# Weight loads of three stages issued ahead of the barrier in front of the stage

## The chip, the cores and the metric

The kernel runs on the eight cores of one Trainium2 chip. Each core does its own share of the work, with no traffic between cores. The metric is the device time of one execution in microseconds (us), which is that of the slowest core.

## The reference

One decoder layer (width 2048) is computed for four prompts of 2048 tokens and 32 samples of 4 new tokens. Each core takes half a prompt (1024 tokens) and four samples (16 tokens), 1040 columns in all. What matters here:

```python
z = rms_norm(x, g_mix) @ w_in                     # 2048 x 10752
u = (z[..., :1024] + b) * sigmoid(z[..., 1024:2048] + b2)      # GLU
q, k, v = rope(...), rope(...), z[...]            # windowed attention -> o_att
conv_out = silu(layer_norm(depthwise_conv31(u))) @ w_pw + b_pw
attn_out = o_att @ w_o_att
x = x + (sigmoid(z[..., O4:O5]) * conv_out + sigmoid(z[..., O5:]) * attn_out) @ w_out
hf = rms_norm(x, g_ffn)
x = x + (silu(hf @ w_gate) * (hf @ w_up)) @ w_down
y = rms_norm(x, g_final)
```

## The kernel before

The program is one long straight list of instructions for each engine. A small scheduler class, `Sched`, writes it: `op` appends a compute instruction, `dma` a transfer, and both derive semaphore waits from string keys that stand for buffers (reads wait for the last writer; writes wait for the last writer and all readers). Each engine runs its list in order. SP issues the plain transfers, POOL (GpSimd) issues nothing but the weight loads, which convert float32 in HBM to bfloat16 in SBUF. Each of the two queues has eight semaphores used in turn, so a transfer also waits for the one eight places before it. `barrier` makes all five engines wait for everything recorded so far, with the semaphores of all transfers among it.

The stages, each ended by a barrier except the last ones:

- A1: key, query and value projections and attention, block by block (up to 740 us); A2: the samples' attention over the caches (up to 957 us).
- A3, norm: ten pieces of the input (eight tiles of 128 rows, 16 sample rows, 30 halo rows) are loaded by SP (`a3_ld`, two buffers in turn), normalised on ACT and DVE, and transposed by TensorE (PE) into `hT`. A barrier follows.
- A3, GLU and convolution: four passes `ph` over 256 columns of each half of the GLU weights. `glu_load(ph)` loads two pieces of 1 MB (bfloat16 size) into half `ph % 2` of the weight buffers W0 and W1; `glu_load(0)` and `glu_load(1)` stand directly behind the barrier. A pass makes two channel blocks `n`, each with 96 matmuls of up to 357 columns for the GLU and 93 for the convolution. A barrier follows.
- Layer norm over the channels (float32 matmuls with a matrix of ones, ACT and DVE work), 75 us, then a barrier.
- A4, gates and mixing: eight passes `jh` over 256 columns. `a4_load(jh)` issues four loads into half `jh % 2`: `wgc` and `wga` (1 MB each, W0 and W1), `w2a` (0.5 MB) and `w2b` (0.25 MB, both W2). A pass has six groups of 16 + 16 + 8 + 4 matmuls of 346 or 347 columns. A barrier follows.
- A5, out-projection: SP loads the residual input `xacc` (eight tiles of 1 MB, one of 16 rows, then the 1 MB gain vector `gbc`). Four passes `j` over 512 columns of `w_out`, each 2 MB, alternate between W0 and W1 (`wload`). A pass has nine tiles of 16 matmuls of 512 columns; each tile ends in one DVE addition of a PSUM bank into `xacc`, with four PSUM banks in turn. Then comes a norm and transposes (`norm_tile`, `transposes`), and the feed-forward stage with `wload` for `w_gate` and `w_up`, without a barrier.

All instructions are recorded at two lines of the helper class: L118 is every compute instruction and L135 every transfer, so the rows below are told apart by engine, tile and time. L92 is a wait.

Of the kernel before, what the change touches and what calls it, by code (L numbers as in the profile page):

```python
# [9 lines left out]
ALU = mybir.AluOpType  # L10
# [165 lines left out]
def v3(ap, a):  # L176
    return ap.rearrange("p (a b) -> p a b", a=a)
# [18 lines left out]
def build_program(stop_after=None, debug=()):  # L196
    nc = bass.Bass("TRN2", target_bir_lowering=False)

    def din(name, shape):
        return nc.dram_tensor(name, list(shape), F32, kind="ExternalInput").ap()  # L200
# [37 lines left out]
    with contextlib.ExitStack() as st:  # L238
        S = Sched(nc, st)
        ARENA_WORDS = 51456  # L240
        arena = st.enter_context(nc.sbuf_tensor("arena", [128, ARENA_WORDS], F32))
        PS = [st.enter_context(nc.psum_tensor("ps%d" % i, [128, 512], F32)) for i in range(8)]
        PSK = [('ps', i) for i in range(8)]
# [43 lines left out]
        W = []  # L287
# [3 lines left out]
        WK = ['W0', 'W1', 'W2']  # L291

        def vcol(row):
            return vecT[:, row:row + 1]
# [41 lines left out]

        def wload(wi, src2d, kc, ncols):
            dst = W[wi][:, 0:kc * ncols].rearrange("p (k n) -> p k n", k=kc)
            S.dma('pool', dst, src2d.rearrange("(k p) n -> p k n", p=128), writes=[WK[wi]])
            return dst  # L340

        def norm_tile(src, src_key, hb, hb_key, np_=128):
# [307 lines left out]
        for g in range(3):  # L650
            qbn = qbn2[g % 2]
            qk = 'qbn%d' % (g % 2)
            for i in range(4):
                bk = i % 2
# [102 lines left out]
        for c in range(8):  # L757
            bk = 4 + (c // 4)
            S.op('pe', lambda e, c=c, bk=bk: e.transpose(out=PS[bk][:, (c % 4) * 120:(c % 4) * 120 + 120], in_=straw[:, c * 128:(c + 1) * 128], identity=identf[0:120, 0:120]),
                 ['xb3_1', 'identf'], [PSK[bk]])  # L760
        for hh in range(2):
            S.op('act', lambda e, hh=hh: e.copy(out=stT[:, 4 * hh:4 * hh + 4, :], in_=v3(PS[4 + hh][:, 0:480], 4)), [PSK[4 + hh]], ['stT'])
        hb3 = [hblk3, ab(LN_BASE + 1856, 1024)]

        def a3_src(t):
# [36 lines left out]
        ubb = [ab(o, 528), ab(o + 528, 528)]; o += 1056  # L802
        ucb = [v3(ab(o, 68), 4), v3(ab(o + 68, 68), 4)]; o += 136
        assert o <= OB + 26624
        def glu_views(hh):
            wa_ = W[0][:, 4096 * hh:4096 * (hh + 1)].rearrange("p (k n) -> p k n", k=16)
            wb_ = W[1][:, 4096 * hh:4096 * (hh + 1)].rearrange("p (k n) -> p k n", k=16)
            return wa_, wb_

        def glu_load(ph):  # L810
            hh = ph % 2
            wa_, wb_ = glu_views(hh)
            S.dma('pool', wa_, w_in[:, 256 * ph:256 * (ph + 1)].rearrange("(k p) n -> p k n", p=128), writes=['W0h%d' % hh])
            S.dma('pool', wb_, w_in[:, 1024 + 256 * ph:1024 + 256 * (ph + 1)].rearrange("(k p) n -> p k n", p=128), writes=['W1h%d' % hh])

        glu_load(0)
        for ph in range(4):
            if ph + 1 < 4:
                glu_load(ph + 1)
            gh = ph % 2  # L820
            wa, wbb = glu_views(gh)
            for n4 in range(2):
                n = 2 * ph + n4
# [5 lines left out]
                                                      in1=mkap(vecT[:, R_WDW + n:R_WDW + n + 1], [[8, 31], [0, 128]]), op=ALU.mult),  # L829
                     ['identb', 'vecT'], [dkey_])  # L830
                S.op('act', lambda e: e.copy(out=ucb[ui][:, :, 0:30], in_=stT[:, n, :].rearrange("p (s r) -> p s r", r=30)), ['stT'], [uckey])
                for ti, (c0, nc_) in enumerate(TG3):
# [36 lines left out]
            S.dma('sp', convs_d[s, 26:30, :], cso2[4 * s:4 * s + 4, :], reads=['cso2'], writes=['convs'])  # L869
        dbg('yT', yT[:, :, :], 'yT')  # L870

        S.barrier()
        o = LN_BASE
        ysq = [af(o, 512), af(o + 512, 512)]; o += 1024
# [35 lines left out]
        mixT = v3(ab(OB, 8320), 16)  # L910
# [4 lines left out]
        t2 = [af(o, 512), af(o + 512, 512)]; o += 1024  # L915
        it = 0

        def a4_views(hh):
            wgc = W[0][:, 4096 * hh:4096 * (hh + 1)].rearrange("p (k n) -> p k n", k=16)
            wga = W[1][:, 4096 * hh:4096 * (hh + 1)].rearrange("p (k n) -> p k n", k=16)  # L920
            w2a = W[2][:, 3072 * hh:3072 * hh + 2048].rearrange("p (k n) -> p k n", k=8)
            w2b = W[2][:, 3072 * hh + 2048:3072 * (hh + 1)].rearrange("p (k n) -> p k n", k=4)
            return wgc, wga, w2a, w2b

        def a4_load(jh):
            hh = jh % 2
            wgc, wga, w2a, w2b = a4_views(hh)
            cs = slice(256 * jh, 256 * (jh + 1))
            S.dma('pool', wgc, w_in[:, O4 + 256 * jh:O4 + 256 * (jh + 1)].rearrange("(k p) n -> p k n", p=128), writes=['W0h%d' % hh])
            S.dma('pool', wga, w_in[:, O5 + 256 * jh:O5 + 256 * (jh + 1)].rearrange("(k p) n -> p k n", p=128), writes=['W1h%d' % hh])  # L930
            S.dma('pool', w2a, w_pw[:, cs].rearrange("(k p) n -> p k n", p=128), writes=['W2ah%d' % hh])
            S.dma('pool', w2b, w_o[:, cs].rearrange("(k p) n -> p k n", p=128), writes=['W2bh%d' % hh])

        a4_load(0)
        for jh in range(8):
            if jh + 1 < 8:
                a4_load(jh + 1)
            hh = jh % 2
            wgc, wga, w2a, w2b = a4_views(hh)
            for n2 in range(2):  # L940
                n = 2 * jh + n2
                for (c0, nc_) in TGN:
                    pb_ = 4 * (it % 2)
                    q = it % 2
                    it += 1
                    wsl = slice(n2 * 128, (n2 + 1) * 128)
                    for k in range(KC):
                        S.op('pe', lambda e: e.matmul(PS[pb_][:, 0:nc_], lhsT=wgc[:, k, wsl], rhs=hT[:, k, c0:c0 + nc_], start=(k == 0), stop=(k == KC - 1)),
                             ['hT', 'W0h%d' % hh], [PSK[pb_]])
                    for k in range(KC):  # L950
                        S.op('pe', lambda e: e.matmul(PS[pb_ + 1][:, 0:nc_], lhsT=wga[:, k, wsl], rhs=hT[:, k, c0:c0 + nc_], start=(k == 0), stop=(k == KC - 1)),
                             ['hT', 'W1h%d' % hh], [PSK[pb_ + 1]])
                    for k in range(8):
                        S.op('pe', lambda e: e.matmul(PS[pb_ + 2][:, 0:nc_], lhsT=w2a[:, k, wsl], rhs=cT[:, k, c0:c0 + nc_], start=(k == 0), stop=(k == 7)),
                             ['cT', 'W2ah%d' % hh], [PSK[pb_ + 2]])
                    for k in range(4):
                        S.op('pe', lambda e: e.matmul(PS[pb_ + 3][:, 0:nc_], lhsT=w2b[:, k, wsl], rhs=oT[:, k, c0:c0 + nc_], start=(k == 0), stop=(k == 3)),
                             ['oT', 'W2bh%d' % hh], [PSK[pb_ + 3]])
                    S.op('act', lambda e: e.activation(out=sgc[q][:, 0:nc_], in_=PS[pb_][:, 0:nc_], func=AF.Sigmoid), [PSK[pb_]], ['sgc%d' % q])
                    S.op('act', lambda e: e.activation(out=sga[q][:, 0:nc_], in_=PS[pb_ + 1][:, 0:nc_], func=AF.Sigmoid), [PSK[pb_ + 1]], ['sga%d' % q])  # L960
                    S.op('dve', lambda e: e.scalar_tensor_tensor(out=t1[q][:, 0:nc_], in0=PS[pb_ + 2][:, 0:nc_], scalar=vcol(R_BPW + n), in1=sgc[q][:, 0:nc_], op0=ALU.add, op1=ALU.mult),
                         [PSK[pb_ + 2], 'sgc%d' % q, 'vecT'], ['t1%d' % q])
                    S.op('dve', lambda e: e.tensor_tensor(out=t2[q][:, 0:nc_], in0=PS[pb_ + 3][:, 0:nc_], in1=sga[q][:, 0:nc_], op=ALU.mult),
                         [PSK[pb_ + 3], 'sga%d' % q], ['t2%d' % q])
                    S.op('dve', lambda e: e.tensor_tensor(out=mixT[:, n, c0:c0 + nc_], in0=t1[q][:, 0:nc_], in1=t2[q][:, 0:nc_], op=ALU.add),
                         ['t1%d' % q, 't2%d' % q], ['mixT'])
        dbg('mixT', mixT[:, :, :], 'mixT')
        if stop_after == 'A4':
# [13 lines left out]
        XK = ['xacc%d' % t for t in range(9)]  # L982
# [3 lines left out]
        TNP = [128] * 8 + [16]  # L986
        load_gbc(1)
        it = 0
        for j in range(4):
            ws = wload(j % 2, w_out[:, 512 * j:512 * (j + 1)], 16, 512)  # L990
            wkey = WK[j % 2]
            for t in range(9):
                bk = it % 4
                it += 1
                np_ = TNP[t]
                for k in range(KC):
                    S.op('pe', lambda e: e.matmul(PS[bk][0:np_, :], lhsT=mixT[:, k, 128 * t:128 * t + np_], rhs=ws[:, k, :], start=(k == 0), stop=(k == KC - 1)),
                         ['mixT', wkey], [PSK[bk]])
                xs_ = xacc[0:np_, t, 512 * j:512 * (j + 1)]
                S.op('dve', lambda e: e.tensor_tensor(out=xs_, in0=PS[bk][0:np_, :], in1=xs_, op=ALU.add), [PSK[bk], XK[t]], [XK[t]])  # L1000
        hfT = mixT
        hb5 = [hblk5, hblk5b]
        norm_tile(xacc[:, 0, :], XK[0], hb5[0], 'hblk5_0')
# [14 lines left out]
        for hs in range(NHS):  # L1018
# [19 lines left out]
            for t in range(9):  # L1038
                for j in range(4):
                    bk = 4 + (itd % 4)  # L1040
                    itd += 1
                    np_ = TNP[t]
# [3 lines left out]
                    xs_ = xacc[0:np_, t, 512 * j:512 * (j + 1)]  # L1046
                    S.op('dve', lambda e: e.tensor_tensor(out=xs_, in0=PS[bk][0:np_, :], in1=xs_, op=ALU.add), [PSK[bk], XK[t]], [XK[t]])
        for t in range(9):
            np_ = TNP[t]
# [158 lines left out]
```

How the kernel before makes its waits and increments, by code:

```python
    def _wait(self, eng, tok, force=False):  # L84
        sem, val = tok
        if not force and eng == 'pe' and sem == 'p_pe':
            return
        if self.waited[eng].get(sem, 0) >= val:
            return
        self.waited[eng][sem] = val
        s = self.sems[sem]
        self.q[eng].append(lambda e, s=s, val=val: e.wait_ge(s, val))
        self.nwaits += 1
# [11 lines left out]
    def op(self, eng, fn, reads=(), writes=()):  # L105
        pk = [k for k in reads if isinstance(k, tuple) and k[0] == 'ps']
        if pk:
            reads = [k for k in reads if not (isinstance(k, tuple) and k[0] == 'ps')]
            writes = list(writes) + pk
        for t in self._deps(reads, writes):
            self._wait(eng, t)
        nm = 'p_' + eng
        self.cnt[nm] += 1
        s = self.sems[nm]
        rec = _Rec()
        fn(rec)
        meth, a, kw = rec.call
        self.q[eng].append(lambda e, meth=meth, a=a, kw=kw, s=s: getattr(e, meth)(*a, **kw).then_inc(s, 1))
        tok = (nm, self.cnt[nm])
        self._record(tok, reads, writes)
        self.ninst[eng] += 1
        return tok
# [1 line left out]
    def dma(self, queue, out, in_, reads=(), writes=(), **kw):  # L124
# [5 lines left out]
        for t in self._deps(reads, writes):  # L130
            self._wait(queue, t, force=True)
        self.cnt[nm] += 16
        s = self.sems[nm]
        self.q[queue].append(
            lambda e, s=s, out=out, in_=in_, kw=kw: e.dma_start(out=out, in_=in_, **kw).then_inc(s, 16))
        tok = (nm, self.cnt[nm])
        self._record(tok, reads, writes)
```

## Time and profile before

| what | value |
|---|---|
| median of 2 runs | 2948.83 us (2947.9 and 2949.77) |
| the profiled execution's own time | 2947.94 us |
| its span on the slowest core (core 4) | 2946.4 us |
| spans of all cores | 2910.7 to 2946.4 us |
| PE busy | 2331.9 us, 79% |
| DVE, ACT, POOL busy | 1002.1, 578.5 and 89.2 us |
| share of the 16 DMA engines, weight queue and plain queue | 29.5% and 16.1% |

A span is the time from the first to the last instruction of a core; the execution's time lies 1.5 us above it. Busy shares are averages over stages with different limits. In the chain of work that ended last, each piece is one that the next waited for.

### The profile page before, as it was taken

How to read it: one execution, taken by the hardware profiler on the slowest of the kernel's cores; microseconds unless marked ns; L12 is line 12 of the kernel's file. 1: busy time of each engine (PE TensorE's matmuls, PEld its weight loads, DVE VectorE, ACT ScalarE, POOL GpSimd, SP SyncE). 2: the span in 40 equal slices, each digit the busy share in tenths (PEclk: the TensorE clock that was granted, in tenths of full speed). 3: DMA queues.
4: the chain of work that ended last, by engine and by line, in shares of the span. 5: the costliest groups of instructions: out<-in, count | busy, mean ns of one | idle time of the engine just before them, and what ended most of it. 6: DMA issues, size and time to landing. Idle time of an engine off the chain costs nothing.

```text
span 2946.4 us, 37296 instructions; the slowest of 8 cores (2910.7 to 2946.4 us)
## 1 busy us (share of the span) xinstructions
PE 2331.9 (79%) x14042; PEld 1325.4 (45%) x14147; DVE 1002.1 (34%) x1478; ACT 578.5 (20%) x1040; POOL 89.2 (3%) x90
## 2 busy tenths in 40 slices
PE   1792884888255279973999939889999999999994
PEld 0351442444022245541566624455555665555652
DVE  1341452455555412222122211323433224433236
ACT  1350441444222401123111100220000000000003
POOL 0000000000000000001011000000000000000000
PEclk9896997999566589996999979889999999999997
DMA  9349569554232563002766364515553335544332
GB/s 196 116 124 163 131 163 160 161 163 132 81 126 79 136 66 40 1 3 21 98 79 79 41 163 70 86 28 86 86 84 60 61 55 86 86 76 68 52 64 116
DMA packets 160724, 271.46 MB, mean 92 GB/s; under 512 B 5017, under 2 KB 138649, under 8 KB 149535
## 3 DMA queue, kind: packets, MB, share of 16 engines
q0 software_dynamic: 140128, 127.93, 29.5%
q1 hardware_dynamic: 20421, 141.15, 16.1%
q8 instruction: 116, 1.90, 0.3%
q14 instruction: 59, 0.48, 0.1%
HBM read 381.27 MB, written 59.99 MB: 150 GB/s over the span
## 4 chain that ended last, share of the span: by engine, by line
PE 75%; DMA 10%; DVE 6%; ACT 4%; issue 3%; another core or an unknown queue 1%; DVEq 0%; POOL 0%; ACTq 0%; SPq 0%; POOLq 0%
PE ps L118 75%; DVE arena L118 6%; ACT arena L118 4%; DMA arena<-w_in 4%; DMA arena<-w_out 1%; DMA arena<-xext 1%; DMA arena<-w_o 1%; DMA arena<-xs 1%; DMA vso<-cv 1%; DMA arena<-sel 0%; ACT L118 0%; DMA arena<-state 0%; DVEq L92 0%; POOL arena L135 0%
## 5 line engine op out<-in xcount | busy, mean ns | idle before, releaser
L118 PE MATMUL ps<-arena 128*128 128x347 bf16 (+10 forms) x14042 | 2331.9, 327 | 577.7 <-DVE arena L118 230.0
L118 PEld LDWEIGHTS ps<-arena 128*128 128x128 bf16 (+2 forms) x14147 | 1325.4, 102 | 1583.7 <-issue 695.8
L118 DVE TENSOR_TENSOR arena<-ps,arena 128x512 f32<-128x512 f32 (+6 forms) x660 | 426.1, 650 | 797.6 <-PE ps L118 794.7
L118 ACT ACTIVATE arena<-ps 128x347 f32<-128x347 f32 (+3 forms) x279 | 131.3, 479 | 1155.1 <-PE ps L118 1155.0
L118 DVE TENSOR_TENSOR arena<-arena 128x128 f32<-128x128 f32 (+7 forms) x449 | 237.8, 548 | 277.6 <-ACT arena L118 250.9
L118 ACT COPY arena<-ps 128x512 f32<-128x512 f32 (+5 forms) x346 | 208.7, 641 | 533.9 <-PE ps L118 515.8
L118 ACT ACTIVATE arena<-arena 128x1 f32<-128x1 f32 (+9 forms) x275 | 204.9, 750 | 311.1 <-PE ps L118 172.3
L118 DVE SCALAR_TENSOR_TENSOR arena<-arena 128x2048 bf16<-128x2048 f32 (+2 forms) x68 | 159.8, 2349 | 138.9 <-ACT arena L118 138.9
L118 DVE SCALAR_TENSOR_TENSOR arena<-ps,arena 128x347 f32<-128x347 f32 (+3 forms) x75 | 43.5, 579 | 353.4 <-PE ps L118 319.5
L118 DVE CAST arena<-arena 128x512 bf16<-128x512 f32 (+2 forms) x111 | 48.1, 434 | 138.0 <-ACT arena L118 101.8
L135 POOL DMA_DIRECT2D arena<-w_in x33 | 38.0, 1155 | 1593.5 <-PE ps L118 813.7
L118 DVE COPY arena<-ps 128x1024 bf16<-128x1024 bf16 (+1 forms) x67 | 44.8, 669 | 75.9 <-ACT arena L118 64.4
L118 ACT ACTIVATE arena<-ps,arena 128x357 f32<-128x357 f32 (+2 forms) x32 | 18.9, 591 | 217.3 <-PE ps L118 217.2
L118 DVE TENSOR_SCALAR arena<-ps,arena 128x512 f32<-128x512 f32 (+1 forms) x16 | 7.9, 493 | 128.5 <-ACT arena L118 127.1
L118 DVE TENSOR_REDUCE arena<-arena 128x16 f32<-128x2048 f32 x15 | 34.3, 2286 | 1.6
L118 ACT ACT_TABLE_LOAD x12 | 15.4, 1283 | 90.5 <-PE ps L118 84.0
L135 POOL DMA_DIRECT2D arena<-w_gate x11 | 12.7, 1151 | 603.2 <-PE ps L118 603.2
L135 POOL DMA_DIRECT2D arena<-w_down x11 | 8.3, 753 | 310.5 <-PE ps L118 310.5
L118 ACT ACTIVATION_READ_ACCUMULATOR arena<-arena 128x1 f32 (+1 forms) x68 | 14.0, 206 | 0.0
L135 POOL DMA_DIRECT2D arena<-w_up x11 | 12.6, 1141 | 40.6 <-PE ps L118 40.6
L135 POOL DMA_DIRECT2D arena<-w_out x4 | 4.6, 1152 | 184.4 <-PE ps L118 105.9
L118 ACT CAST arena<-ps 128x16 bf16<-128x16 f32 x4 | 0.9, 227 | 38.6 <-PE ps L118 38.6
(10 smaller groups left out, 25.4 us busy)
## 6 DMA issues: line engine op xcount, KB each, us to landing
arena<-xext SPq DMA_DIRECT2D x53, 1024.0 KB
arena<-w_in POOLq DMA_DIRECT2D x24, 1024.0 KB, 14.8
arena<-w_gate POOLq DMA_DIRECT2D x11, 2048.0 KB, 15.5
arena<-w_up POOLq DMA_DIRECT2D x11, 2048.0 KB, 23.6
arena<-w_down POOLq DMA_DIRECT2D x11, 2048.0 KB, 12.8
arena<-w_in POOLq DMA_DIRECT2D x9, 2048.0 KB, 41.3
arena<-ck SPq DMA_DIRECT2D x8, 1024.0 KB
arena<-cv SPq DMA_DIRECT2D x8, 1024.0 KB
```

Source lines behind the costliest of these rows:

```text
L118: self.q[eng].append(lambda e, meth=meth, a=a, kw=kw, s=s: getattr(e, meth)(*a, **kw).then_inc(s, 1))
L135: lambda e, s=s, out=out, in_=in_, kw=kw: e.dma_start(out=out, in_=in_, **kw).then_inc(s, 16))
```

## The change

Three groups of weight loads are issued earlier in program order, and the out-projection is cut into narrower passes.

- `glu_load(0)` and `glu_load(1)` stand ahead of the norm part of A3, behind the barrier that ends A2.
- `a4_load(0)` and `a4_load(1)` stand ahead of the barrier that ends the convolution, so ahead of the layer norm.
- A5 has eight passes of 256 columns instead of four of 512. Four buffers (the halves of W0 and W1) hold one pass each. `a5_load(0)` to `a5_load(3)` stand ahead of the barrier that ends A4; `a5_load(4)` to `(7)` stand in the loop. The matmuls and additions of A5 are 256 wide, twice as many.
- `wload` also writes the keys of both halves.

The diff, without the definitions that are moved as they are:

```diff
 def wload(wi, src2d, kc, ncols):
-    S.dma('pool', dst, src2d.rearrange("(k p) n -> p k n", p=128), writes=[WK[wi]])
+    S.dma('pool', dst, src2d.rearrange("(k p) n -> p k n", p=128), writes=[WK[wi], WK[wi] + 'h0', WK[wi] + 'h1'])
...
+        glu_load(0)
+        glu_load(1)
         hb3 = [hblk3, ab(LN_BASE + 1856, 1024)]
...
-        glu_load(0)
         for ph in range(4):
-            if ph + 1 < 4:
+            if ph >= 1 and ph + 1 < 4:
                 glu_load(ph + 1)
...
+        a4_load(0)
+        a4_load(1)
         S.barrier()
         o = LN_BASE
...
-        a4_load(0)
         for jh in range(8):
-            if jh + 1 < 8:
+            if jh >= 1 and jh + 1 < 8:
                 a4_load(jh + 1)
...
+        def a5_buf(jh):
+            wi, hh = (jh % 4) // 2, jh % 2
+            ws_ = W[wi][:, 4096 * hh:4096 * (hh + 1)].rearrange("p (k n) -> p k n", k=16)
+            return ws_, 'W%dh%d' % (wi, hh)
+
+        def a5_load(jh):
+            ws_, key_ = a5_buf(jh)
+            S.dma('pool', ws_, w_out[:, 256 * jh:256 * (jh + 1)].rearrange("(k p) n -> p k n", p=128), writes=[key_])
+
+        for jh in range(4):
+            a5_load(jh)
         S.barrier()
         xacc = v3(af(OB + 9216, 18432), 9)
...
-        for j in range(4):
-            ws = wload(j % 2, w_out[:, 512 * j:512 * (j + 1)], 16, 512)
-            wkey = WK[j % 2]
+        for jh in range(8):
+            if jh >= 4:
+                a5_load(jh)
+            ws, wkey = a5_buf(jh)
             for t in range(9):
...
-                    S.op('pe', lambda e: e.matmul(PS[bk][0:np_, :], ...
+                    S.op('pe', lambda e: e.matmul(PS[bk][0:np_, 0:256], ...
```

On POOL, between the norm part of A3 and A4 (`w_in`, `w_pw` and `w_o` are the weights in HBM, `arena` is the SBUF; `p_pe`, `p_act` and `p_dve` are the engines' semaphores, `d_pool` and `d_sp` those of transfers; a row with all of them is the first behind a barrier):

```order
 L135 DMA arena<-w_in 128x16x256 x3
-L135 DMA arena<-w_in 128x16x256 [waits d_pool1,p_pe]
-L135 DMA arena<-w_in 128x16x256 [waits d_pool2,p_pe]
-L135 DMA arena<-w_in 128x16x256 [waits d_pool3,p_pe]
-L135 DMA arena<-w_in 128x16x256 [waits d_pool4,p_pe]
-L135 DMA arena<-w_in 128x16x256 [waits p_pe,p_act,p_dve,d_sp0,d_sp1,d_sp5,d_sp6,d_sp7,d_pool0,d_pool5,d_pool6,d_pool7]
-L135 DMA arena<-w_in 128x16x256
+L135 DMA arena<-w_in 128x16x256 [waits p_pe,p_act,p_dve,d_sp0,d_sp1,d_sp2,d_sp3,d_sp4,d_sp5,d_sp6,d_sp7,d_pool1,d_pool2,d_pool3,d_pool4]
+L135 DMA arena<-w_in 128x16x256 [waits p_pe] x3
+L135 DMA arena<-w_in 128x16x256 [waits d_pool5,p_pe]
+L135 DMA arena<-w_in 128x16x256 [waits d_pool6,p_pe]
```

The first four GLU loads now stand on the other side of the barrier that ends the norm part (which moved down to the third `glu_load`), and the first A4 loads wait for PE alone, not for a barrier.

On PE, at the first GLU matmuls (357 columns) and at the first matmul of the layer norm (347 columns, behind the last convolution matmul):

```order
-L118 MATMUL ps<-arena 128x357 [waits p_pe,p_act,p_dve,d_sp0,d_sp1,d_sp2,d_sp3,d_sp4,d_sp5,d_sp6,d_sp7,d_pool1]
-L118 MATMUL ps<-arena 128x357 x15
-L118 MATMUL ps<-arena 128x357 [waits d_pool2]
-L118 MATMUL ps<-arena 128x357 x31
+L118 MATMUL ps<-arena 128x357 [waits p_pe,p_act,p_dve,d_sp0,d_sp1,d_sp2,d_sp3,d_sp4,d_sp5,d_sp6,d_sp7,d_pool1,d_pool2,d_pool3,d_pool4]
+L118 MATMUL ps<-arena 128x357 x47
...
-L118 MATMUL ps<-arena 128x347 [waits p_pe,p_act,p_dve,d_sp0,d_sp1,d_sp5,d_sp6,d_sp7]
+L118 MATMUL ps<-arena 128x347 [waits p_pe,p_act,p_dve,d_sp0,d_sp1,d_sp5,d_sp6,d_sp7,d_pool0,d_pool1,d_pool2,d_pool3,d_pool4,d_pool5,d_pool6,d_pool7]
```

The waits for the weights became part of the barriers: PE waits for all four GLU loads ahead of the first GLU matmul, and for all eight A4 loads ahead of the layer norm.

On POOL, at the end of A4 and in A5:

```order
-L135 DMA arena<-w_out 128x16x512 [waits p_pe,p_act,p_dve,d_pool0,d_pool1,d_pool2,d_pool3,d_pool4,d_pool5,d_pool6,d_pool7]
-L135 DMA arena<-w_out 128x16x512
-L135 DMA arena<-w_out 128x16x512 [waits d_pool1,p_pe]
-L135 DMA arena<-w_out 128x16x512 [waits d_pool2,p_pe]
...
+L135 DMA arena<-w_out 128x16x256 [waits d_pool1,p_pe]
+L135 DMA arena<-w_out 128x16x256 [waits d_pool2,d_pool5,p_pe]
+L135 DMA arena<-w_out 128x16x256 [waits d_pool3]
+L135 DMA arena<-w_out 128x16x256 [waits d_pool4,d_pool6,p_pe]
+L135 DMA arena<-w_out 128x16x256 [waits p_pe,p_act,p_dve,d_pool0,d_pool1,d_pool2,d_pool3,d_pool4,d_pool7]
+L135 DMA arena<-w_out 128x16x256 [waits p_pe] x3
```

Four loads of half the size moved ahead of the barrier, and the barrier waits for them; nothing moved on SP, whose `xacc` loads stay behind the same barrier.

## Rows read from the trace of the kernel before

**Rows 1.** Spans of the cores, us, and mean granted TensorE clock.

```profile
core 1: 2945.8 us, clock 0.903
core 4: 2946.4 us, clock 0.903
```

**Rows 2.** Waits of core 4: total us, times, longest us.

```profile
PE ps L118 <- DMA arena<-w_in: 165.7, 10, 45.6
PE ps L118 <- DMA arena<-w_out: 46.6, 1, 46.6
```

**Rows 3.** Chain that ended last, A3 to first GLU block: start, us, what.

```profile
957.71 6.32 DMA arena<-state
...
986.56 5.39 DMA arena<-xext
...
1007.84 4.20 DMA arena<-xext
...
1021.88 24.22 DMA arena<-w_in
...
1046.24 15.09 PE ps L118 x80
```

**Rows 4.** The same chain, end of the convolution, layer norm and A4.

```profile
1265.31 20.97 PE ps L118 x137
...
1305.02 0.67 issue
...
1379.92 0.68 ACT arena L118
...
1384.43 29.06 DMA arena<-w_o
...
1413.63 307.76 PE ps L118 x2072
```

**Rows 5.** The same chain, A5.

```profile
1723.65 43.85 DMA arena<-w_out
...
1768.01 12.78 PE ps L118 x49
...
1889.37 5.67 PE ps L118 x25
```

**Rows 6.** POOL in order of time: start, us, operation [idle before <-releaser].

```profile
1020.75 4.56 POOL L135 DMA_DIRECT2D arena<-w_in  x4 [556.73 <-issue]
...
1444.99 1.16 POOL L135 DMA_DIRECT2D arena<-w_in  x1 [55.86 <-PE ps L118]
...
1449.53 0.77 POOL L135 DMA_DIRECT2D arena<-w_o  x1
...
1639.86 1.16 POOL L135 DMA_DIRECT2D arena<-w_in  x1 [33.66 <-PE ps L118]
```

**Rows 7.** Loads issued at 1023.3 and at 1449.8: KB, us from issue to landing.

```profile
arena<-w_in POOLq DMA_DIRECT2D x1, 1024.0 KB, 32.2
...
arena<-w_o POOLq DMA_DIRECT2D x1, 256.0 KB, 17.9
```

**Rows 8.** Stretches: length, busy PE, PEld, DVE, ACT, POOL; PEclk, DMA share, GB/s.

```profile
957.00:1020.70 63.70, 18.05 (x168) 15.59 (x168) 30.05 (x21) 34.37 (x53) 0.00 (x0) 0.50 0.43 146
1723.60:1768.00 44.40, 0.00 (x0) 0.14 (x2) 0.00 (x0) 0.00 (x0) 2.31 (x2) 0.51 1.01 270
```

**Rows 9.** DMA queues from 1724 to 1760: packets, MB, share of 16 engines.

```profile
q1 hardware_dynamic: 1263, 9.17, 75.6%
q0 software_dynamic: 1086, 1.11, 23.0%
```

**Rows 10.** DVE in A5, in order of time, two tiles.

```profile
1777.01 0.69 DVE L118 TENSOR_TENSOR arena<-ps,arena 128x512 f32<-128x512 f32 x1 [2.76 <-PE ps L118]
1780.47 0.69 DVE L118 TENSOR_TENSOR arena<-ps,arena 128x512 f32<-128x512 f32 x1 [2.76 <-PE ps L118]
```

**Rows 11.** Weight loads of PE from 1768 to 1896: count, busy us, mean ns.

```profile
L118 PEld LDWEIGHTS ps<-arena 128*128 128x128 bf16 x510 | 50.2, 99 | 62.4 <-issue 4.2
```

More of the change, by code:

```diff
@@ L762, in build_program, with glu_views, glu_load @@
             S.op('act', lambda e, hh=hh: e.copy(out=stT[:, 4 * hh:4 * hh + 4, :], in_=v3(PS[4 + hh][:, 0:480], 4)), [PSK[4 + hh]], ['stT'])
+        def glu_views(hh):
+            wa_ = W[0][:, 4096 * hh:4096 * (hh + 1)].rearrange("p (k n) -> p k n", k=16)
+            wb_ = W[1][:, 4096 * hh:4096 * (hh + 1)].rearrange("p (k n) -> p k n", k=16)
+            return wa_, wb_
+        def glu_load(ph):
+            hh = ph % 2
+            wa_, wb_ = glu_views(hh)
+            S.dma('pool', wa_, w_in[:, 256 * ph:256 * (ph + 1)].rearrange("(k p) n -> p k n", p=128), writes=['W0h%d' % hh])
+            S.dma('pool', wb_, w_in[:, 1024 + 256 * ph:1024 + 256 * (ph + 1)].rearrange("(k p) n -> p k n", p=128), writes=['W1h%d' % hh])
+        glu_load(0)
+        glu_load(1)
         hb3 = [hblk3, ab(LN_BASE + 1856, 1024)]
@@ L804, in build_program @@
         assert o <= OB + 26624
[L805 to L814, printed above, removed]
-        glu_load(0)
         for ph in range(4):
-            if ph + 1 < 4:
+            if ph >= 1 and ph + 1 < 4:
                 glu_load(ph + 1)
@@ L870, in build_program, with a4_views, a4_load @@
         dbg('yT', yT[:, :, :], 'yT')
+        def a4_views(hh):
+            wgc = W[0][:, 4096 * hh:4096 * (hh + 1)].rearrange("p (k n) -> p k n", k=16)
+            wga = W[1][:, 4096 * hh:4096 * (hh + 1)].rearrange("p (k n) -> p k n", k=16)
+            w2a = W[2][:, 3072 * hh:3072 * hh + 2048].rearrange("p (k n) -> p k n", k=8)
+            w2b = W[2][:, 3072 * hh + 2048:3072 * (hh + 1)].rearrange("p (k n) -> p k n", k=4)
+            return wgc, wga, w2a, w2b
+        def a4_load(jh):
+            hh = jh % 2
+            wgc, wga, w2a, w2b = a4_views(hh)
+            cs = slice(256 * jh, 256 * (jh + 1))
+            S.dma('pool', wgc, w_in[:, O4 + 256 * jh:O4 + 256 * (jh + 1)].rearrange("(k p) n -> p k n", p=128), writes=['W0h%d' % hh])
+            S.dma('pool', wga, w_in[:, O5 + 256 * jh:O5 + 256 * (jh + 1)].rearrange("(k p) n -> p k n", p=128), writes=['W1h%d' % hh])
+            S.dma('pool', w2a, w_pw[:, cs].rearrange("(k p) n -> p k n", p=128), writes=['W2ah%d' % hh])
+            S.dma('pool', w2b, w_o[:, cs].rearrange("(k p) n -> p k n", p=128), writes=['W2bh%d' % hh])
+        a4_load(0)
+        a4_load(1)
         S.barrier()
@@ L916, in build_program @@
         it = 0
[L918 to L932, printed above, removed]
-        a4_load(0)
         for jh in range(8):
-            if jh + 1 < 8:
+            if jh >= 1 and jh + 1 < 8:
                 a4_load(jh + 1)
@@ L996, in build_program @@
                 for k in range(KC):
-                    S.op('pe', lambda e: e.matmul(PS[bk][0:np_, :], lhsT=mixT[:, k, 128 * t:128 * t + np_], rhs=ws[:, k, :], start=(k == 0), stop=(k == KC - 1)),
+                    S.op('pe', lambda e: e.matmul(PS[bk][0:np_, 0:256], lhsT=mixT[:, k, 128 * t:128 * t + np_], rhs=ws[:, k, :], start=(k == 0), stop=(k == KC - 1)),
                          ['mixT', wkey], [PSK[bk]])
-                xs_ = xacc[0:np_, t, 512 * j:512 * (j + 1)]
-                S.op('dve', lambda e: e.tensor_tensor(out=xs_, in0=PS[bk][0:np_, :], in1=xs_, op=ALU.add), [PSK[bk], XK[t]], [XK[t]])
+                xs_ = xacc[0:np_, t, 256 * jh:256 * (jh + 1)]
+                S.op('dve', lambda e: e.tensor_tensor(out=xs_, in0=PS[bk][0:np_, 0:256], in1=xs_, op=ALU.add), [PSK[bk], XK[t]], [XK[t]])
         hfT = mixT
```

## Prediction

> **What bounds the kernel now.** I read the spans first: the slowest core is core 4, with core 1 only 0.6 us behind it [rows 1], so the sum is made on core 4's trace. Next the waits, for the total that PE spends on weight transfers [rows 2]: 46.6 us for `w_out` in a single wait, and 165.7 us for `w_in`, most of that at the group switches of A1, which the change doesn't touch. The chain of waits then says where the rest lies. It is PE work through nearly all of the program, broken at three stage starts by a weight load on which everything waits: 24.22 us of `w_in` before the GLU [rows 3], 29.06 us before A4 [rows 4], 43.85 us of `w_out` before A5 [rows 5]. In each case the load is issued only after the barrier. These three gaps, 97 us together, are the most that can be won. How much of it is won depends on what each barrier waits for now, since a barrier waits for every transfer issued before it.
>
> **First term, the GLU loads.** Now the four loads leave at 1020.75 [rows 6], and the GLU matmuls of the first block end at 1046.24 + 15.09 = 1061.3, the last 80 of 96 [rows 3]. Afterwards, if nothing delays the barrier, PE starts at about 1020.75 and does all 96: 15.09 us for 80, plus 16 at the A4 rate of 307.76 us / 2072 = 148.5 ns for 347 columns [rows 4], so 153 ns for 357, which makes 17.5 us. The end would be 1038.3, a gain of 23.
>
> Against that stands the new company of the loads. They leave at about 957, with the input tiles of the norm part. The chain there waits for transfers 25.8 us: 6.32 us for `state` and four waits for input tiles, of which the longest is 5.39 and the shortest 4.20 us [rows 3]. How much these grow is bounded by the one place where both queues were full, A5: SP's queue moved 9.17 MB of 10.28 there, 11% went to the weights by bytes and 23% by engine time [rows 9]. So the waits grow by 11 to 30%, 3 to 8 us; I take 4, nearer to the bytes, because weights are not in flight beside every tile. Second question: do the weights land in time? The second load landed at 1046.1, the third at 1023.05 + 32.2 = 1055.2 [rows 3, 7], 9 us apart, so four need some 43 us alone. The stage lasts 63.7 us with a DMA share of 0.43 [rows 8], which leaves 36 us free, and a quarter of the other 27: about 43. They land just as the stage ends, and I add nothing. The term is 23 - 4 = **19 us**; its ends are 3 (below, third rival) and 23.
>
> The Trainium skill's page "DMA: Bandwidth & Descriptors" (Queues, rings and completion order) says that each DMA engine goes round-robin between the queues that have work, a packet at a time. By it the tiles would be slowed by more than I take, if packets of the two queues cost the same time; the trace of A5 shows 75.6% of the time for SP's queue against 23.0%, so not half each.
>
> **Second term, the A4 loads.** After the layer norm ACT ends at 1380.6 [rows 4]; PE leaves the barrier ahead of the layer norm 0.67 us after the last instruction [rows 4], so here at 1381.3. It then has 8 x 6 x 44 = 2112 matmuls at 148.5 ns, a rate that already holds one start at the low clock: 313.7 us, end at 1695.0. Now it ends at 1413.63 + 307.76 = 1721.4. Gain 26.4.
>
> The price is at the barrier before the layer norm, which now waits for eight A4 loads. `a4_load(0)` needs the buffers of the third GLU pass and is long done. `a4_load(1)` needs those of the last pass. Its GLU matmuls end at 1286.28 [rows 4], and W0's half is free 16 matmuls earlier, at 1283.8. In the steady part of A4 the same four loads took from 1444.99 to 1449.53 + 17.9 = 1467.4, that is 22.4 us [rows 6, 7]: landing at 1306.2, where PE now starts the layer norm at 1305.7. Cost 1 us with the release. If they took the 32.2 us that the four needed from 1381.3 to 1413.5 [rows 4], the cost would be 10. I take 1, since only these four are in flight, as in the steady part. POOL waits at `a4_load(1)` with nothing behind it but later weights. The term is **25.4 us**, ends 16 and 26.4.
>
> **Third term, A5.** Here the loads can't leave early. `a5_load(0)` needs pass 6's buffer, but `a5_load(1)` and `(3)` need those of pass 7, the last. A pass takes (1639.86 - 1444.99) / 5 = 38.97 us [rows 6], so pass 7's `wgc` half is free at 1639.86 + 2 x 38.97 = 1717.8, and `a5_load(2)` stands in line behind it. Three loads of 1 MB leave between 1717.8 and 1720.5, against PE's end at 1721.4. From the first issue, 22.4 us are the low end (2.75 MB, steady) and 34.5 the high end (the third of the burst at 1020.75, landed 1055.2); I take 30, nearer to the burst. The barrier opens at 1748, 20 us before PE's present start of 1768.01 [rows 5].
>
> But SP waits at the same barrier. Its nine `xacc` loads, which now run beside the `w_out` loads and are over when PE starts, leave at 1748. They are 8.5 MB; at 270 GB/s, the rate of both queues in the present gap [rows 8], that is 32 us, and with 2 us to start the last lands at 1782. The additions on DVE wait for them in order, and PE has four banks: it can do 12 tiles, then needs the bank of the ninth addition. So at 1782 it has 60 of 72 tiles left. A tile of 512 columns takes 3.46 us [rows 10], 216 ns a matmul; the line through 216 and 148.5 ns gives 111 ns at 256 columns, 1.78 us a tile. 60 tiles are 107 us, and 2 us for the low clock at a start: the first 49 matmuls took 12.78 us, where 25 later ones took 5.67 [rows 5]. End 1891, now 1889.37 + 5.67 = 1895.0. The narrow passes alone cost 72 x 1.78 - 36 x 3.46 = 3.6 us, already in this. The term is **4 us**; with 1742 and 270 GB/s it is 13, with 1752 and 230 GB/s it is -5. The loads of the feed-forward stage are issued when the same buffers come free as now, and the norm between covers them; I cost them at nothing (without that cover the first of them would show as a new PE wait at its start).
>
> Sum: 2947.94 - 19 - 25.4 - 4 = 2899.5, **2900 us**. The profiled execution is 0.9 us below the median of the runs, which I leave.
>
> **Rivals.** *Everything in A5 is covered too.* If the three loads land in 22.4 us plus some, at 1742, and tiles arrive faster than PE uses them (1 MB in 1.78 us), PE runs through 72 tiles, 128 us and 2 for the clock: end 1872, gain 23 instead of 4, **2881 us**. For it: SP has the engines to itself. Against: 270 GB/s gives 3.9 us a tile.
>
> *The loads land late at the two barriers.* The prefetch then moves the wait in front of the barrier and does little more: 9 us more at the layer norm, as above, and A5 at its low end, 9 us worse than taken: **2918 us**. For it: the first load of a burst lands slowly (the second of two took 24.22 us [rows 3]).
>
> *The norm part starves.* If the weights take half of the engines whenever both queues have work, the four tile waits, some 19.5 us, double, and of the first term 3 are left: **2916 us**. For it: weights come in many small packets and are never out of work. Against: rows 9.
>
> *Slower than before: the weight load of each 256-column matmul is no longer hidden.* A load of the 128 x 128 operand is busy 99 ns [rows 11]; beside 148 or 216 ns of streaming it has room, beside 107 only 8 ns. If the whole of it came on top in all 1152 matmuls, that is 114 us: **3014 us**. The change is slower than before from 42 ns a matmul on (48.4 us / 1152). Against it: 347-column matmuls run at 148.5 ns each, loads and all, 4 ns over their columns at 2.4 GHz.
>
> The page "TensorE: Matmul & The Clock Gate" (Part 3, The mechanism) says that weight loads overlap running matmuls only when they go to other row groups. By that rule even the present matmuls would take 148 + 99 ns; the trace of A4 shows 148.5, so it disagrees, and I keep the rival at a small chance.
>
> **How the numbers follow.** The forecast's own case has 0.54, with 2886 to 2912; the covered A5 0.14; the starved norm part 0.17; the late barriers 0.12; uncovered weight loads 0.02; 0.01 is left. The range from 2881 to 2920 takes in all but the weight loads and the outer parts of the others. Two per cent, about what a measurement can tell from no change, is 59 us: 2889. Below it lie the covered A5 and some 0.06 of the forecast's own case, so faster by over 2% has 0.20, slower 0.02, and within 2% 0.78.
>
> **What would show it.** Right: no PE wait for `w_in` at the GLU and at A4; the norm part ends 2 to 8 us later than now counted from A2's end; the layer norm starts at most 2 us later after the last convolution matmul; in A5 a PE gap of about 27 us after A4 instead of 46.6, and then some 10 us of PE waits on DVE, behind `xext`, within the first 13 tiles; a tile of A5 takes 1.75 to 1.8 us. Wrong: a norm part that is longer by over 10 us, a gap of over 8 us before the layer norm, an A5 that runs without PE waits in its first passes, or tiles of over 2 us.

## The result and the profile after

The changed kernel takes 2918.78 us (median of 16 runs) against 2949.77 us (15 runs of the kernel before), a ratio of 0.9908 with a 95% interval of 0.9884 to 0.9932: 31 us saved by the medians and 27 by the ratio, where 49 were forecast. In the profiled execution (2948.40 us), and in one other run that the ratio takes in (2941.56 us), cores 0 and 1 were granted a lower clock, so stages are read on the other six, and kernels are compared below by the medians of undisturbed runs (2917.8 us for the changed kernel).

Spans of the changed kernel:

```profile
core 0: 2946.6 us, clock 0.896
...
core 2: 2911.1 us, clock 0.909
core 3: 2899.4 us, clock 0.908
core 4: 2895.7 us, clock 0.909
...
core 7: 2912.3 us, clock 0.907
```

Core 4, on which the forecast was made, fell from 2946.4 [rows 1] to 2895.7 us: by 50.7, about what was forecast. The time is that of the slowest core, though, and the mean span of cores 2 to 7 fell only from 2931.8 to 2904.9, by 26.9 us. Over more runs (33 of the kernel before, 12 of the changed one) the mean over the eight cores fell from 2937.9 to 2905.9 us and the slowest core from 2948.3 to 2915.9, both by 32; the traced execution of the kernel before had a lower mean than most, so the stage means below show some 5 us less than the runs. Core 4 had been slowest because its waits for weights were among the longest; core 7 went from 2923.7 to 2912.3 and is now the last of the six.

The stages, from starts and ends of PE's groups in the timeline of each core, as means over cores 2 to 7 in us ("norm" runs from the transposes of `state` to the last transpose of A3; "LN" from the first matmul of the layer norm to the first of A4):

| | norm | wait | GLU, conv | wait | LN | A4 | gap | A5 |
|---|---|---|---|---|---|---|---|---|
| before | 53.5 | 15.8 | 265.1 | 2.6 | 88.3 | 321.5 | 43.4 | 127.0 |
| after | 68.9 | 2.2 | 259.7 | 7.7 | 77.3 | 314.4 | 21.5 | 137.4 |

The first three columns together went from 334.4 to 330.8 (forecast -19, measured -3.6), the next three from 412.4 to 399.4 (forecast -25.4, measured -13.0), the last two from 170.4 to 158.9 (forecast -4, measured -11.5). Before and behind them nothing moved by over 2 us on the mean. On core 4 alone the three terms were -5.9, -22.0 and -18.4.

The chain of waits of core 4, from the norm part to the GLU (start, us, what), answers to [rows 3]:

```profile
955.72 4.76 DMA arena<-state
...
968.30 12.12 DMA arena<-xext
...
985.83 11.88 DMA arena<-xext
...
1003.12 9.34 DMA arena<-xext
...
1021.50 3.08 DMA arena<-xext
...
1033.24 16.21 PE ps L118 x96
```

The 24.22 us wait for `w_in` is gone and all 96 matmuls run in one piece, as forecast. But of the four waits for input tiles, 4.2 to 5.4 us before, three are now 9 to 12 us (the last is 3.08). The queues of that stretch on core 4, 957 to 1016 (packets, MB, share of 16 engines):

```profile
q0 software_dynamic: 8213, 4.17, 68.9%
q1 hardware_dynamic: 1278, 8.83, 42.9%
```

The weights (q0) take 62% of the busy time of the two queues for a third of the bytes. In the rows from which the forecast scaled, they took 23.0% beside SP's 75.6% [rows 9].

The chain of core 4 in A5, in place of the 43.85 us of [rows 5]:

```profile
1688.73 21.02 DMA arena<-w_out
1714.60 21.60 DMA arena<-xext
1736.94 108.04 PE ps L118 x976
```

The gap is halved. Then the residual input lands last, at 1736, and the other 976 matmuls of 256 columns run in one piece at 110.7 ns (108.04 / 976). While the residual streams, core 4 moves up to 418 GB/s (columns as in [rows 8]):

```profile
1712.00:1716.00 4.00, 4.00 (x22) 2.87 (x21) 0.10 (x1) 0.00 (x0) 0.00 (x0) 0.56 1.00 401
1716.00:1720.00 4.00, 4.00 (x39) 3.59 (x37) 0.76 (x2) 0.00 (x0) 0.00 (x0) 1.00 1.00 418
```

Among PE's waits on core 4 from 1020 to 2000 there is none for `w_in` any more. The waits in A5, from 1705 to 1760 (total us, times, longest), show DVE waiting for the residual input, and PE behind DVE for only 4.5 us:

```profile
PE ps L118 <- DMA arena<-w_out: 20.1, 1, 20.1
DVE arena L118 <- DMA arena<-xext: 8.6, 3, 3.2
PE ps L118 <- DVE arena L118: 4.5, 4, 1.7
```

At the barrier before the layer norm, the chain of core 2 shows what the wait of 2.6 us became, there 12.3:

```profile
1278.31 12.55 DMA convs<-arena
...
1290.93 5.16 DMA convs<-arena
...
1296.15 4.97 DMA convs<-arena
...
1301.19 2.49 DMA convs<-arena
...
1304.98 11.75 PE ps L118 x30
```

Four stores of 16 KB, one behind the other, end last here, and not the prefetched weights. The same stores end last on cores 0, 1, 3, 5 and 6. On core 7 it is a weight load that ends last:

```profile
1283.26 23.20 DMA arena<-w_o
...
1307.34 11.25 PE ps L118 x30
```

### The profile page after: what moved, and what is told of

Same layout as the page of the kernel before. It is cut to its first block, busy times and chain, and to the rows that moved or that the text cites. A ratio compares the mean times of both kernels' runs of the same rounds, so it can differ in the third digit from the quotient of the medians.

```text
span 2946.6 us, 38732 instructions; the slowest of 8 cores (2895.7 to 2946.6 us)
## 1 busy us (share of the span) xinstructions
PE 2374.0 (81%) x14723; PEld 1392.9 (47%) x14723; DVE 1007.9 (34%) x1514; ACT 579.0 (20%) x1040; POOL 93.8 (3%) x94
## 4 chain that ended last, share of the span: by engine, by line
PE 76%; DMA 10%; DVE 6%; ACT 4%; issue 2%; another core or an unknown queue 1%; SPq 0%; DVEq 0%; ACTq 0%; POOLq 0%
PE ps L118 76%; DVE arena L118 6%; ACT arena L118 4%; DMA arena<-w_in 3%; DMA arena<-xext 3%; DMA arena<-w_out 1%; DMA convs<-arena 1%; DMA arena<-xs 1%; DMA vso<-cv 1%; DMA arena<-sel 0%; SPq L135 0%; ACT L118 0%; DMA arena<-state 0%; DMA arena<-masks 0%
## 5 line engine op out<-in xcount | busy, mean ns | idle before, releaser
L118 PE MATMUL ps<-arena 128*128 128x347 bf16 (+11 forms) x14723 | 2374.0, 323 | 535.6 <-DVE arena L118 252.2
L118 PEld LDWEIGHTS ps<-arena 128*128 128x128 bf16 (+3 forms) x14723 | 1392.9, 103 | 1516.3 <-issue 670.0
L118 DVE SCALAR_TENSOR_TENSOR arena<-arena 128x2048 bf16<-128x2048 f32 (+2 forms) x68 | 159.9, 2352 | 158.6 <-ACT arena L118 158.6
L118 DVE SCALAR_TENSOR_TENSOR arena<-ps,arena 128x347 f32<-128x347 f32 (+3 forms) x75 | 43.4, 579 | 305.5 <-PE ps L118 271.6
L118 ACT ACT_TABLE_LOAD x12 | 15.4, 1283 | 49.9 <-PE ps L118 43.4
L135 POOL DMA_DIRECT2D arena<-w_up x11 | 12.6, 1142 | 47.6 <-PE ps L118 47.6
## 6 DMA issues: line engine op xcount, KB each, us to landing
arena<-w_in POOLq DMA_DIRECT2D x24, 1024.0 KB, 20.2
```

Of the source, the lines that this page charges most:

```text
L118: self.q[eng].append(lambda e, meth=meth, a=a, kw=kw, s=s: getattr(e, meth)(*a, **kw).then_inc(s, 1))
L135: lambda e, s=s, out=out, in_=in_, kw=kw: e.dma_start(out=out, in_=in_, **kw).then_inc(s, 16))
```

## The experiments

**The theory** (S in the expectations) after this: the GLU weights in flight beside the norm part slow its input tiles, and this eats the first term; the other two terms are real. **Rivals:** the barriers, which now wait for the prefetched loads, eat the gains; or the narrow passes of A5 are what gains there, and its prefetch is worth nothing. The table gives the stage means of each run as above (e7 over cores 4 to 7, the others over all eight) and the median time.

| run | norm | wait | GLU, conv | wait | LN | A4 | gap | A5 | us |
|---|---|---|---|---|---|---|---|---|---|
| e1 | 54.0 | 13.6 | 265.1 | 5.2 | 77.4 | 314.4 | 22.0 | 138.2 | 2917.8 |
| e2 | 68.5 | 2.2 | 258.4 | 2.6 | 86.9 | 322.2 | 20.2 | 137.5 | 2932.1 |
| e3 | 69.2 | 2.2 | 259.4 | 5.5 | 76.8 | 314.8 | 46.5 | 127.5 | 2929.4 |
| e4 | 53.2 | 1.8 | 259.7 | 4.9 | 76.5 | 314.6 | 22.2 | 137.6 | 2902.3 |
| e5 | 68.6 | 2.2 | 259.4 | 5.4 | 76.8 | 314.4 | 42.3 | 129.7 | 2928.0 |
| e6 | 53.5 | 1.8 | 259.7 | 4.3 | 77.3 | 314.4 | 21.9 | 138.0 | 2902.7 |
| e7 | 54.5 | 1.8 | 259.3 | 6.2 | 77.3 | 314.6 | 1.5 | 148.4 | 2886.4 |
| e8 | 61.6 | 2.0 | 259.8 | 4.6 | 77.5 | 314.7 | 23.0 | 137.9 | 2911.1 |
| e9 | 68.1 | 2.2 | 259.6 | 4.2 | 76.5 | 314.6 | 20.7 | 137.7 | 2917.6 |
| e10 | 54.0 | 1.8 | 259.5 | 3.0 | 76.3 | 314.4 | 1.5 | 147.6 | 2883.6 |
| e11 | 43.5 | 10.8 | 259.4 | 6.1 | 77.5 | 314.3 | 22.7 | 138.0 | 2902.1 |
| e12 | 42.2 | 1.8 | 259.5 | 3.0 | 75.6 | 314.1 | 1.5 | 146.5 | 2869.3 |

**Each group of loads put back behind its barrier, alone.** e1, the GLU loads:

```diff
-        glu_load(0)
-        glu_load(1)
         hb3 = [hblk3, ab(LN_BASE + 1856, 1024)]
...
+        glu_load(0)
         for ph in range(4):
-            if ph >= 1 and ph + 1 < 4:
+            if ph + 1 < 4:
```

> The changed kernel with the GLU loads behind the barrier again, the rest as changed. Theory S (the weight loads take DMA time from the input tiles of the norm part, which gives back most of the GLU gain): 4 to 9 us slower than the changed kernel, with a norm part of 53 to 55 us and a wait of 11 to 20 us behind it. Theory F (the GLU term is 19 us as forecast, and what is missing was lost in A4 or A5): 19 us slower.

Ratio 0.987 (0.9813 to 0.9927), 2917.8 us: no slower than with the prefetch. The norm part is 54.0 us again, and the wait and the broken GLU start are back: 332.7 for the first three columns against 330.8. The prefetch as made is worth some 2 us of a possible 19.

e2, the A4 loads:

```diff
-        a4_load(0)
-        a4_load(1)
         S.barrier()
         o = LN_BASE
...
+        a4_load(0)
         for jh in range(8):
-            if jh >= 1 and jh + 1 < 8:
+            if jh + 1 < 8:
```

> The changed kernel with the A4 loads behind the barrier after the layer norm again. Theory S (the second set lands after the convolution has ended, so the barrier before the layer norm takes 1 to 10 us of the gain): 14 to 22 us slower than the changed kernel; the wait before the layer norm is 2.6 us on every core and the one before A4 is 15 to 32 us. Theory F (the barrier costs 1 us): 25 us slower.

Ratio 0.9929 (0.9898 to 0.9961), 2932.1 us, 14 us slower than the changed kernel, and than e1, which ran on the same chip and was as fast. The wait before the layer norm is 2.6 again, LN and A4 are 17 us longer. The second term is 12 to 14 us.

e3, A5 wholly as before (four passes of 512 columns, loads behind the barrier):

```diff
-        for jh in range(4):
-            a5_load(jh)
         S.barrier()
...
-        for jh in range(8):
-            if jh >= 4:
-                a5_load(jh)
-            ws, wkey = a5_buf(jh)
+        for j in range(4):
+            ws = wload(j % 2, w_out[:, 512 * j:512 * (j + 1)], 16, 512)
+            wkey = WK[j % 2]
```

> The changed kernel with A5 as it was: four passes of 512 columns, loads behind the barrier. Theory S (the residual input arrives at some 400 GB/s when no weights run beside it, so A5 hardly waits for it): 13 to 18 us slower than the changed kernel. Theory F (270 GB/s, the A5 term is 4 us): 4 us slower.

Ratio 0.9917 (0.9888 to 0.9946), 2929.4 us: A5 is worth 12 us by the runs (15 by the stage means, 174.0 against 158.9), not 4. e5 keeps the narrow passes and puts the first four loads behind the barrier:

```diff
+        S.barrier()
         for jh in range(4):
             a5_load(jh)
-        S.barrier()
```

> The changed kernel with the eight narrow passes of A5, but with their first four loads behind the barrier, beside the residual input. Theory S (A5 gains because the loads leave 5 to 45 us earlier and the residual input then streams alone; the narrow passes cost 3.6 us by themselves): 8 to 14 us slower than the changed kernel, a gap of 30 to 42 us after A4. Rival (the gain of A5 comes from the smaller first pass, 1 MB in place of 2 MB): no slower than the changed kernel.

Ratio 0.9925 (0.9913 to 0.9937), 2928.0 us. The gap is 42.3, though the first pass needs only half as many bytes, so narrow passes alone are worth 1 to 2 us (e5 against e3), no more than can be measured, and the early issue is the gain: that rival falls.

**Where the GLU weights may fly.** e4 issues the same four loads one stage earlier, behind the barrier that ends A1, beside A2 (the definitions of `glu_views` and `glu_load` move with them):

```diff
         S.barrier()
+        glu_load(0)
+        glu_load(1)
         o = A2_BASE
...
-        glu_load(0)
-        glu_load(1)
         hb3 = [hblk3, ab(LN_BASE + 1856, 1024)]
```

> The changed kernel with the first four GLU loads issued at the start of A2, behind the barrier that ends A1, so that they run beside A2 and not beside the norm part. Theory S: the norm part is 53 to 55 us again and nothing waits behind it: 12 to 16 us faster than the changed kernel. Rival (the norm part is longer for another reason than the weight traffic, such as the order of the issues): its length stays at 66 to 73 us and the time too. If A2's cache loads suffer in their turn, A2 is longer by up to 10 us.

Ratio 0.9815 (0.975 to 0.988), 2902.3 us, 15 us faster than e1. Norm part, wait and GLU are 53.2, 1.8 and 259.7: 314.7, or 19.7 below the kernel before, which is the first term at its forecast size of 19. A2 doesn't pay for it: the norm part starts at 967.5 us on the mean, against 969.2 in e1. e8 leaves only `glu_load(0)` ahead of the norm part:

```diff
         glu_load(0)
-        glu_load(1)
         hb3 = [hblk3, ab(LN_BASE + 1856, 1024)]
...
-            if ph >= 1 and ph + 1 < 4:
+            if ph + 1 < 4:
                 glu_load(ph + 1)
```

> The changed kernel with the first two GLU loads ahead of the norm part and the next two behind its barrier: half the weight traffic beside the input tiles. Theory S (the norm part grows with the bytes beside it): a norm part of 59 to 63 us, 4 to 9 us faster than the changed kernel. Rival (any weight traffic costs the whole): a norm part of 66 to 70 us and the same time.

Ratio 0.9867 (0.9852 to 0.9882), 2911.1 us. The norm part is 61.6: half the bytes, half the growth (8 of 15 us). The chain of its core 4 shows when:

```profile
963.95 6.86 DMA arena<-xext
...
972.83 9.56 DMA arena<-xext
...
994.68 4.91 DMA arena<-xext
...
1004.99 5.02 DMA arena<-xext
```

The first tiles wait 7 to 10 us, the later ones about 5 as before: the weight queue moved nothing on this core after 1000. That left open whether the bytes cost or how few tile loads are outstanding. e11 is the changed kernel with six input tile buffers instead of two (four of them in space that is free until the GLU):

```diff
+        xb3 += [af(OB + 2048 * i, 2048) for i in range(4)]
...
-            xi = 1 if t == 9 else t % 2
+            xi = t % 6
...
-        a3_ld(0)
-        a3_ld(1)
+        for t in range(6):
+            a3_ld(t)
...
-            if t + 2 < 10:
-                a3_ld(t + 2)
+            if t + 6 < 10:
+                a3_ld(t + 6)
```

> The changed kernel with six input tile buffers instead of two in the norm part, so that up to six tile loads are outstanding beside the weight loads. Theory D (the plain queue gets little of the DMA engines there because only one or two of its loads are outstanding, and each tile's round trip is exposed): a norm part of 50 to 60 us, 8 to 15 us faster than the changed kernel. Rival B (the bytes set it: tiles and weights together need the time): the norm part stays at 66 to 70 us.

Ratio 0.984 (0.9827 to 0.9853), 2902.1 us. With the weights beside it the norm part takes 43.5 us, less than the 53.5 that it took without them. Queues of core 4 from 967 to 1012, and its waits from 960 to 1060:

```profile
q1 hardware_dynamic: 1181, 8.49, 55.5%
q0 software_dynamic: 5671, 2.89, 53.5%
```

```profile
PE ps L118 <- DMA arena<-w_in: 9.2, 1, 9.2
...
ACT arena L118 <- DMA arena<-xext: 1.0, 3, 0.5
```

With more tile loads outstanding both queues get the same share, and the norm part waits 1.0 us for tiles. The weights pay: on core 4 they land 9 us late. So it was the depth of the tile queue, not the bytes, that decided who waits. The bytes still cost time: norm part and wait together take 54.3 us here and 44.0 in e12, which has six buffers and no weights beside the norm part. And six buffers shorten the norm part without any weights too (54.0 in e10, 42.2 in e12), so the 16 us that e11 gains on the changed kernel are not all due to the weights.

**What the barriers cost.** In e6 (with e4's edit) the barrier before the layer norm doesn't wait for the second set of A4 weights, whose readers wait for it themselves:

```diff
-    def barrier(self, engines=('pe', 'act', 'dve', 'pool', 'sp')):
-        toks = [(nm, c) for nm, c in self.cnt.items() if c > 0]
+    def barrier(self, engines=('pe', 'act', 'dve', 'pool', 'sp'), ahead=0):
+        names, idx = self.rings['pool']
+        late = [names[(idx - 1 - i) % len(names)] for i in range(ahead)]
+        toks = [(nm, c - 16 * late.count(nm)) for nm, c in self.cnt.items() if c - 16 * late.count(nm) > 0]
...
         a4_load(1)
-        S.barrier()
+        S.barrier(ahead=4)
```

> The GLU loads ahead of A2 as in the run before, and the barrier ahead of the layer norm no longer waits for the second set of A4 loads (the matmuls that read them still do). Theory S: the wait before the layer norm falls from 3.5 to 6.3 us to 2.6 us, 1 to 4 us faster than with the GLU loads ahead of A2 alone. Rival: those loads then run on beside the layer norm and A4 waits for them, the same time.

Ratio 0.9838 (0.9823 to 0.9853), 2902.7 us, no gain on e4's 2902.3; the wait stays at 4.3 us on the mean. So the second set is not what ends most of it. The chain of core 0:

```profile
1271.19 5.42 DMA convs<-arena
...
1276.68 6.09 DMA convs<-arena
...
1282.83 5.10 DMA convs<-arena
...
1288.00 2.26 DMA convs<-arena
...
1291.17 11.76 PE ps L118 x30
```

The four stores share the key `convs`, so each waits for the one before it. SP's issue of the four, in the kernel before (core 4) and in the changed kernel (core 2):

```profile
1289.03 5.57 SPq L135 DMA_DIRECT2D convs<-arena  x4
...
1278.31 23.13 SPq L135 DMA_DIRECT2D convs<-arena  x4
```

On core 4 of the changed kernel it took 16.18 us. e9 gives each its own key, in the changed kernel:

```diff
-            S.dma('sp', convs_d[s, 26:30, :], cso2[4 * s:4 * s + 4, :], reads=['cso2'], writes=['convs'])
+            S.dma('sp', convs_d[s, 26:30, :], cso2[4 * s:4 * s + 4, :], reads=['cso2'], writes=['convs%d' % s])
```

> The changed kernel with a scheduler key of its own for each of the four small stores of the last convolution rows, so that they no longer wait for one another. Theory K (the barrier before the layer norm waits on most cores for this chain of stores, each slowed by the A4 loads in flight): the wait is then set by the landing of the second set, 3 to 8 us on every core, 1 to 4 us faster than the changed kernel. Rival (the second set of A4 loads is the last on all cores that matter): the same wait of 3 to 12 us and the same time.

Ratio 0.9898 (0.9883 to 0.9912), 2917.6 us. The wait falls to 4.2 us (3.4 to 6.0), the time by no more than can be measured. On core 2 a weight load now ends last:

```profile
1288.63 19.38 DMA arena<-w_o
```

e7 is e6 with the barrier before A5 freed too, of the last three `w_out` loads:

```diff
             a5_load(jh)
-        S.barrier()
+        S.barrier(ahead=3)
```

> As the kernel with the freed barrier ahead of the layer norm, and the barrier ahead of A5 no longer waits for the last three out-projection loads either, so that the residual input leaves at once, beside them, and the first pass starts at once. Theory S: the plain queue takes most of the DMA time, the second pass waits for its weights; within 5 us of the kernel with one freed barrier. Rival (the barrier itself is the cost): 10 to 18 us faster.

Ratio 0.9782 (0.9767 to 0.9797), 2886.4 us, 16 less than e6. I had expected 5 at most, since the residual input would be waited for instead. It is, but it also starts sooner. Core 4's chain from the end of A4, and its waits from 1680 to 1728:

```profile
1659.94 21.70 PE ps L118 x147
...
1687.35 35.41 DMA arena<-xext
...
1723.49 109.95 PE ps L118 x976
```

```profile
DVE arena L118 <- DMA arena<-xext: 33.4, 7, 11.6
...
PE ps L118 <- DVE arena L118: 16.9, 9, 4.8
```

The residual leaves at the end of A4 (first issue at 1683.35), and the 976 matmuls start 41.9 us after that end (1659.94 + 21.70 to 1723.49). On core 4 of e6 it leaves at 1707.72, and they start 56.2 us after the end of A4 (1682.25 to 1738.40). The gap is 1.5 us and A5 148.4: together 149.9, against 159.9 in e6. The rival that the barrier itself costs holds here. e10 has the edits of e7 and of e9:

> The kernel with the GLU loads ahead of A2 and both barriers freed of the weights, plus the separate keys for the four stores. Theory K: the wait before the layer norm is 2.6 us again on every core and the time 1 to 4 us below the kernel without the keys. Rival (a wait for anything else in flight takes its place): 3 to 6 us stay.

Ratio 0.9777 (0.9764 to 0.979), 2883.6 us; the wait before the layer norm is 3.0 us on every core. With stores in parallel and the barrier freed of the second set, what the prefetch cost there is gone; neither edit did it alone. e12 adds e11's six tile buffers to e10:

> All at once: GLU loads ahead of A2, both barriers freed, separate keys, six input tile buffers. Theory D: without weights beside it and with six tiles ahead the norm part no longer waits for tiles: 42 to 50 us instead of 53 to 55, 4 to 12 us faster than the same kernel with two buffers. Rival (the norm part is bound by its ACT and DVE work): 53 to 55 us and the same time.

Ratio 0.9729 (0.9712 to 0.9746), 2869.3 us from two runs: 2.7% faster than the kernel before, and the fastest version. The norm part takes 42.2 us, 1.3 less than with weights beside it (e11).

## Why the forecast was right in direction and too large

**The first term failed at one step**, the growth of the norm part. "So the waits grow by 11 to 30%, 3 to 8 us; I take 4": the norm part grew by 15.4 us on the mean of six cores (52.6 to 55.0 before, 66.7 to 72.8 after). The scale came from A5, where SP issued eight loads before it waited for one; A3 has two outstanding. That a full queue kept its share says nothing about a queue that runs empty between tiles. e4 (no growth with the weights elsewhere), e8 (half) and e11 (1.3 us over e12, with six loads outstanding in both) show it. The rest of the term was right: the loads landed in time, PE ran 96 matmuls without a break, and e4 measured 19.7.

This was the third rival, "the norm part starves", down to its size: it left 3 of the term, and 3.6 were measured. The page that I set aside, "DMA: Bandwidth & Descriptors" of the Trainium skill (Queues, rings and completion order), was the better guide to the direction: by its rule of turns, a packet at a time, the tiles are slowed more than A5 shows, and they were. Equal turns are not shown by any run here: in e11 the two queues had about equal time (55.5% and 53.5%) for 1181 and 5671 packets of the profile.

**The second term was mis-sized: 25.4 forecast, 13.0 measured.** Two things did it. LN and A4 together became 22.8 us shorter on core 4 (forecast 26.4) but 18.1 on the mean, since the first loads had landed sooner on others: they took 401.0 us on core 3 before and 415.6 on core 4. And the price at the barrier was 5.1 instead of 1. The forecast looked at `a4_load(1)` alone. It did not see that the same barrier waits for four small stores in a row, each of which the weight traffic slows; e6, e9 and e10 show that. With the stores in parallel (e9) the wait is 1.6 us over the kernel before, so for `a4_load(1)` alone a price of 1 was nearly right.

**The third term was too small: 4 forecast, 11.5 measured.** The gap was read as 27 us and was 20.1 on core 4, because three loads landed within 24 us of the first issue: the low end, not the burst. The residual input took 26 us from the barrier, not 34: the 270 GB/s of [rows 8] was a rate with weights in the mix; from 1712 to 1736, almost without weights, it was 367 (418 at best), and in e7, beside weights again, 280 (1684 to 1722). Behind `xext` PE waited 4.5 us, not 10. The narrow matmul held: 110.7 ns against 111, and no weight load was uncovered. That the barrier delays SP, and so the residual input, was named in the forecast; e7 measures its price at 10 (stage means) to 16 us (runs). One end of the term was added wrongly: a barrier that opens at 1742 in place of 1748 makes it 10 us, not 13.

**Over all three stands the choice of core 4.** The sum for it was right to 2 us (50.7 against 48.4) by luck: errors of -13, -3 and +14 cancelled, and some 4 us lay outside the three terms. Core 4 was the slowest of eight in the execution traced before and is the fastest of the six after. Its waits were long in that one execution; in the 33 other runs of the kernel before each of the eight cores was the slowest at least once, core 4 in seven. Waits for weights in the kernel before, from 950 to 2000 (total us, times, longest), core 3:

```profile
PE ps L118 <- DMA arena<-w_in: 41.2, 4, 24.4
...
PE ps L118 <- DMA arena<-w_out: 40.3, 1, 40.3
```

and core 4, beside the 46.6 us for `w_out` of [rows 2]:

```profile
PE ps L118 <- DMA arena<-w_in: 56.4, 4, 32.4
```

Core 4 had 21.5 us more to win than core 3. A wait that differs from core to core, taken from the slowest of them, gives the gain of that core; once it is gone another core is last, and the time falls by about the mean.

Of the list of what would show it, no `w_in` wait at the GLU and A4, and the tile time (16 x 110.7 ns = 1.77 us) came out as forecast; the norm part longer by over 10 us was named as the sign of a wrong forecast, and it came. So did, on five of the eight cores, the gap of over 8 us before the layer norm.

## What to carry to other kernels

Put a prefetch beside a stage that moves little data, or give that stage enough loads in flight first. Weights beside the norm part with its two input buffers (DMA share 0.43 before the change) cost about as much as they saved; beside A2 (share 0.27 on core 4, 740 to 957) they saved 15 us. With six buffers the stage itself no longer suffers from them, but here those buffers gained 14 us on their own (e12 against e10). A barrier that waits for everything issued makes each prefetch, and each small store slowed by it, part of the path, so let the readers wait for the prefetched data instead. And cost a wait on all cores, not on the slowest.

## What the runs showed of the hardware that was not expected

Stores of 16 KB, issued one behind the other, took 1.7 to 12.6 us each in the changed kernel, beside weight loads; before, all four were issued in 5.57 us. While the residual input streamed without weights, core 4 reached 418 GB/s (1716 to 1720) and core 3 432 (1720 to 1724), both with a DMA share of 1.0; with weights in the mix the engines were as busy at 270 [rows 8]. These times count from each core's own first instruction, so the traces don't show which cores streamed at the same moment. And the weights' part of the two queues' busy time beside the norm part went from 62% with two tile buffers to 49% with six.
